# Hybrid decoder layer on eight cores: attention in units of eight heads instead of four, between the convolution's matmuls

**Profile.** How to read it: one execution, slowest core, us unless ns; L and a number is a source line. 1 busy time by engine, 2 the same in 40 slices (tenths; PEclk the granted TensorE clock), 3 DMA queues, 4 the chain that set the end, 5 groups by cost and what they waited for, 6 DMA issues and landing times.

```text
span 1827.2 us, 29485 instructions; the slowest of 8 cores (1825.8 to 1827.2 us)
## 1 busy us (share of the span) xinstructions
PE 1796.1 (98%) x10384; PEld 944.2 (52%) x10384; DVE 717.5 (39%) x1854; ACT 457.2 (25%) x1124; POOL 164.3 (9%) x191
## 2 busy tenths in 40 slices
PE   5999999999999999999999999999999999999997
PEld 2465654554554555555444444456655555544443
DVE  0000376766766666444222121222222222246766
ACT  0111244554555554111111111111111111004321
POOL 3000000000000000000000000000000000004432
PEclk9999999999999999999999999999999999999999
DMA  9940525302302202322245444446444444476733
GB/s 145 169 78 1 90 40 110 48 17 32 48 8 41 47 1 48 55 41 35 50 83 84 73 70 75 83 75 105 72 66 69 70 70 70 100 166 204 222 127 115
DMA packets 41276, 141.76 MB, mean 78 GB/s; under 512 B 5872, under 2 KB 9456, under 8 KB 38128
## 3 DMA queue, kind: packets, MB, share of 16 engines
q0 software_dynamic: 27440, 97.36, 33.1%
q1 hardware_dynamic: 13696, 42.51, 7.9%
HBM read 218.72 MB, written 22.42 MB: 132 GB/s over the span
## 4 chain that ended last, share of the span: by engine, by line
PE 98%; DMA 1%; DVE 0%; issue 0%; POOL 0%; DVEq 0%; ACT 0%; ACTq 0%; POOLq 0%
PE ps L442 26%; PE ps L453 26%; PE ps L348 14%; PE ps L461 13%; PE ps L481 13%; PE ps L358 2%; PE ps L402 2%; DMA RING<-w 1%; PE ps L415 1%; PE ps L375 1%; PE ps L320 1%; POOL XT L785 0%; DVE RING L757 0%; PE ps L390 0%; PE ps L384 0%
## 5 line engine op out<-in xcount | busy, mean ns | idle before, releaser
L442 PE MATMUL ps<-XT,RING 128*128 128x512 bf16 (+2 forms) x2560 | 494.2, 347 | 0.0
L453 PE MATMUL ps<-XT,RING 128*128 128x512 bf16 (+2 forms) x2560 | 483.7, 347 | 0.0
L453 PEld LDWEIGHTS ps<-XT,RING 128*128 128x128 bf16 x2560 | 250.5, 98 | 220.1
L442 PEld LDWEIGHTS ps<-XT,RING 128*128 128x128 bf16 x2560 | 241.8, 98 | 207.5 <-issue 13.2
L720 DVE SCALAR_TENSOR_TENSOR SCR<-SCR,ps 128x512 f32<-128x512 f32 (+2 forms) x80 | 48.6, 608 | 481.4 <-PE ps L461 481.4
L781 POOL DMA_DIRECT2D RING<-w x140 | 74.5, 539 | 1256.9 <-PE ps L442 533.9
L348 PE MATMUL ps<-XT,RING 128*128 128x512 bf16 (+2 forms) x768 | 147.6, 355 | 20.4 <-DMA RING<-w 13.8
L512 ACT ACTIVATE SCR<-SCR,nm 128x257 f32<-128x257 f32 (+1 forms) x272 | 133.9, 494 | 93.6 <-DVE nm L640 86.9
L570 ACT ACTIVATE SCR<-ps 128x512 f32<-128x512 f32 (+2 forms) x80 | 42.7, 534 | 426.1 <-PE ps L453 426.1
L640 DVE CUSTOM_DVE_ANT_0 SCR<-ps,negd,nsnk 128x256 f32<-128x256 f32 (+1 forms) x256 | 106.6, 472 | 61.9 <-PE ps L375 56.9
L461 PE MATMUL ps<-QA,RING 128*128 128x512 bf16 (+2 forms) x640 | 130.7, 347 | 0.0
(11 more groups left out here) (125 smaller groups left out, 1373.9 us busy)
## 6 DMA issues: line engine op xcount, KB each, us to landing
RING<-w POOLq DMA_DIRECT2D x140, 512.0 KB, 6.5
y<-RING SPq DMA_DIRECT2D x16, 1024.0 KB, 4.9
XT<-x SPq DMA_DIRECT2D x18, 512.0 KB, 5.7
XT<-xt POOLq DMA_DIRECT2D x8, 512.0 KB, 24.5
YC<-w POOLq DMA_DIRECT2D x8, 512.0 KB, 44.4
YC<-x SPq DMA_DIRECT2D x16, 256.0 KB, 6.5
QA<-x SPq DMA_DIRECT2D x16, 256.0 KB, 6.6
XT<-wo POOLq DMA_DIRECT2D x2, 2048.0 KB, 31.3
```

What stands on the lines that cost most here:

```text
L442: ins = e.matmul(bank(b)[:, 0:w], lhsT=slot(i)[:, kc, :], rhs=xcut(n)[:, kc, :], start=kc == 0, stop=kc == 15)
L453: ins = e.matmul(bank(b)[:, 0:w], lhsT=slot(i)[:, kc, :], rhs=xcut(n)[:, kc, :], start=kc == 0, stop=kc == 15)
```

**Old kernel.**

- median of 3 runs: 1828.3 us
- lowest: 1828.17 us
- the profiled execution's own time: 1828.7 us
- its span on the slowest core: 1827.2 us (all cores 1825.8 to 1827.2)
- TensorE (PE) busy: 1796.1 us, 98% of the span
- VectorE (DVE) busy: 717.5 us, 39%
- ScalarE (ACT) busy: 457.2 us, 25%
- GpSimd (POOL) busy: 164.3 us, 9%
- chain that ended last: PE 98%, DMA 1%

**Reference program.**

```python
def short_conv(u, prev, conv_w):
    L = u.shape[1]
    u_pad = jnp.concatenate([prev.astype(u.dtype), u], axis=1)
    y = conv_w[0] * u_pad[:, 0:L]
    for tap in range(1, CONV_W):
        y = y + conv_w[tap] * u_pad[:, tap:tap + L]
    return y, u_pad[:, -(CONV_W - 1):]

def sink_window_attend(q, k, v, delta, valid, sinks):
    s = jnp.einsum('...qkgd,...skd->...kgqs', q.astype(jnp.float32), k.astype(jnp.float32)) * (HEAD_DIM ** -0.5)
    s = s - alibi_slopes()[:, :, None, None] * delta
    s = jnp.where(valid, s, NEG)
    sink = sinks.astype(jnp.float32).reshape(N_KV_HEADS, GROUP)[:, :, None, None]
    m = jnp.maximum(jnp.max(s, axis=-1, keepdims=True), sink)
    p = jnp.exp(s - m)
    denom = jnp.sum(p, axis=-1, keepdims=True) + jnp.exp(sink - m)
    return jnp.einsum('...kgqs,...skd->...qkgd', p / denom, v.astype(jnp.float32)).astype(q.dtype)

def hybrid_layer(x, conv_prev, attend_fn, w_in, conv_w, w_conv_out, w_attn_out, w_out, ln_g, ln_b):
    proj = jnp.einsum('bld,de->ble', x, w_in)
    gb, gc, h, z_c, q, k, v, z_a, gate_c, gate_a = jnp.split(proj, SPLIT_OFFSETS, axis=-1)
    conv_out, conv_state = short_conv(gc * h, conv_prev, conv_w)
    y_c = jax.nn.silu(z_c) * gb * conv_out
    o, k_state, v_state = attend_fn(q, k, v)          # window of 128, 16 heads of 64, 4 KV heads
    y_a = jax.nn.silu(z_a) * o
    merged = (jax.nn.sigmoid(gate_c) * jnp.einsum('blc,cd->bld', y_c, w_conv_out)
              + jax.nn.sigmoid(gate_a) * jnp.einsum('bla,ad->bld', y_a, w_attn_out))
    out = jnp.einsum('bld,de->ble', merged, w_out)
    return layer_norm(ALPHA * x + out, ln_g, ln_b), k_state, v_state, conv_state
```

**Modification.** A unit now has all eight heads of one tile and one half of the KV heads, 34 units in all. One gap holds PV of the unit before and the scores of the next, and one gap later in the same round (after part 3, or after part 1 of the last cut) holds both halves of the transposes. Scores take four banks (3 to 6), and the transposes write into the first two of them; PV fills one whole bank; the convolution's parts rotate over three banks. The buffers of exponentials, transposed P and u are single. The taps become an item of their own (ct), after part 2, that ends with the multiplication by gb out of PSUM; what is left of ce comes after part 3. The weights of the convolution (from the second block on) and the sample caches are loaded in quarters, each issued when the convolution has come so far. The two stores that keep the old cache rows no longer wait for attention. Cut from the diff below: renamed constants and tables, the sample units' matmuls, and the same renaming of banks at ScalarE's copies.

```diff
@@ -22,8 +22,7 @@
 NRING = 8
 HALVES = [(0, 1), (2, 3, 4)]
 
-UNITS = [(0, j, rp) for j in range(2) for rp in range(2)] + [(16, j, sp) for j in range(2) for sp in range(2)] + \
-        [(t, j, rp) for t in range(1, 16) for j in range(2) for rp in range(2)]
+UNITS = [(1, 0), (1, 1), (2, 0), (2, 1), (0, 0), (16, 0), (16, 1), (3, 0), (3, 1), (0, 1)] + [(t, j) for t in range(4, 16) for j in range(2)]
 
 
 def head(j, half, r):
@@ -56,19 +55,25 @@
                 w += [("c", c, n, part)]
                 if part == 0:
                     w += [("cg", c, n)]
+
+                if part == 0 and (n < 4 or c < 2):
+                    w += [("pv", unit(g - 1))] if unit(g - 1) else []
+                    w += [("s", unit(g))] if unit(g) else []
+                    g += 1
                 if part == 1:
                     w += [("cu", c, n)]
+                    if n < 4 or c < 2:
+                        w += [("n", unit(g - 1))] if unit(g - 1) else []
+                    elif unit(g - 1):
+                        w += [("pt", unit(g - 1))]
+                if part == 2:
+                    w += [("ct", c, n)]
                 if part == 3:
                     w += [("ce", c, n)]
-
-                if part in (0, 2) and (n < 4 or part == 0):
-                    w += [("n", unit(g - 1))] if unit(g - 1) else []
-                    w += [("pv", unit(g - 3))] if unit(g - 3) else []
-                    w += [("s", unit(g))] if unit(g) else []
-                    g += 1
-                if part in (1, 3) and (n < 4 or part == 3):
-                    w += [("pt", unit(g - 2))] if unit(g - 2) else []
-    assert g - 3 >= nu
+                    if n < 3 or c < 2:
+                        w += [("pt", unit(g - 1))] if unit(g - 1) else []
+    w += [("pv", unit(g - 1))]
+    assert g == nu
...
@@ -163,17 +169,19 @@
...
-        tbuf = [SCR[:, 0:1040].rearrange("p (i s) -> p i s", i=4), SCR[:, 1040:2080].rearrange("p (i s) -> p i s", i=4)]
-        Pn = SCR[:, 2080:2592].bitcast(BF16).rearrange("p (i s) -> p i s", i=4)
-        PTs = [SCR[:, 2592 + 512 * i:3104 + 512 * i].bitcast(BF16).rearrange("p (a b s) -> p a b s", a=2, b=2) for i in range(2)]
-        ubuf2 = [SCR[:, 3616 + 514 * i:4130 + 514 * i] for i in range(2)]
-        ubuf = [b_[:, 2:514] for b_ in ubuf2]
+        tbuf = SCR[:, 0:2080].rearrange("p (i s) -> p i s", i=8)
+        P = SCR[:, 2080:3104].bitcast(BF16).rearrange("p (i s) -> p i s", i=8)
+
+        PT = SCR[:, 3104:4128].bitcast(BF16).rearrange("p (c a b s) -> p c a b s", c=2, a=2, b=2)
+
+        ubuf2 = SCR[:, 4128:4642]
+        ubuf = ubuf2[:, 2:514]
...
@@ -265,8 +273,11 @@
...
+
+        QUARTERED = range(8, 40)
+
         def ring_ready(e, i):
-            e.wait_ge(d_w[i % NRING], 16 * (i // NRING + 1))
...
@@ -285,7 +295,9 @@
...
-        BS, BPT, BPV = (4, 5), 6, 7
+        BS, BPV = (3, 4, 5, 6), 7
+
+        CB = {it: (ORD[it] - 1) % 3 for it in WORK if it[0] == "c"}
 
...
@@ -360,74 +372,82 @@
...
                 elif kind == "s":
                     u = it[1]
-                    t, j, h_ = u
+                    t, j = u
                     n = CUT_OF[t]
-                    take(BS[0], (v_t, 4 * o_))
-                    take(BS[1])
+                    take(BS[0], (v_t, 8 * o_))
+                    for b in BS[1:]:
+                        take(b)
                     e.wait_ge(a_k, ORD[("k", j, n)])
                     e.wait_ge(a_q, q_cnt[1])
                     e.wait_ge(v_q, q_cnt[0])
                     if t < 16:
                         k0 = max(t - 1, 0) * 128
-                        for ri in range(2):
+                        for rp in range(2):
+                            for ri in range(2):
+                                for half in range(2):
+                                    hs = slice(half * 64, half * 64 + 64)
+                                    ins = e.matmul(bank(BS[2 * rp + half])[:, ri * 256 + unit_lo(u):ri * 256 + 256],
+                                                   lhsT=qT[hs, 4 * j + 2 * rp + ri, t * 128:(t + 1) * 128],
+                                                   rhs=kT[hs, j, k0:(t + 1) * 128], start=True, stop=True)
...
                     ins.then_inc(p_s, 1)
                 elif kind == "pt":
                     u = it[1]
-                    b = take(BPT, (a_pt, o_))
-                    e.wait_ge(d_id, 48)
-                    e.wait_ge(v_n, 4 * ORD[("n", u)])
-                    for half in range(2):
-                        for blk in range(1 if u[0] == 0 else 0, 2):
-                            for ri in range(2):
-                                c0 = ((half * 2 + blk) * 2 + ri) * 128
-                                ins = e.transpose(bankb(b)[:, c0:c0 + 128], Pn[:, half * 2 + ri, blk * 128:(blk + 1) * 128], identb[:])
-                    ins.then_inc(p_pt, 1)
+                    e.wait_ge(d_id, 16)
+                    e.wait_ge(v_t, 8 * ORD[("s", u)])
+                    for rp in range(2):
+                        b = take(BS[rp], (a_pt, 2 * (o_ - 1) + rp + 1))
+                        e.wait_ge(v_n, 8 * (o_ - 1) + 4 * (rp + 1))
+                        for half in range(2):
+                            for blk in range(1 if u[0] == 0 else 0, 2):
+                                for ri in range(2):
+                                    c0 = ((half * 2 + blk) * 2 + ri) * 128
+                                    ins = e.transpose(bankb(b)[:, c0:c0 + 128], P[:, 4 * rp + half * 2 + ri, blk * 128:(blk + 1) * 128], identb[:])
+                        ins.then_inc(p_pt, 1)
                 elif kind == "pv":
                     u = it[1]
-                    t, j, h_ = u
+                    t, j = u
                     b = take(BPV, (a_pv, o_))
-                    P = PTs[UN[u] % 2]
-                    e.wait_ge(a_pt, ORD[("pt", u)])
+                    e.wait_ge(a_pt, 2 * o_)
                     e.wait_ge(a_v, ORD[("v", t)])
-                    if t < 16:
-                        for blk in range(1 if t == 0 else 0, 2):
+                    for rp in range(2):
+                        Pt = PT[:, rp]
+                        c_ = 256 * rp
+                        if t < 16:
+                            for blk in range(1 if t == 0 else 0, 2):
+                                for half in range(2):
+                                    g = 2 * j + half
+                                    ins = e.matmul(bank(b)[half * 64:half * 64 + 64, c_:c_ + 256], lhsT=vT[:, t - 1 + blk, g * 64:(g + 1) * 64],
+                                                   rhs=Pt[:, half, blk, :], start=blk == 0 or t == 0, stop=blk == 1, tile_position=(0, half * 64))
...
@@ -435,9 +455,7 @@
                     i = R_CONV + 4 * c + part
                     ce = ORD[("ce", c, n)]
                     ring_ready(e, i)
-                    b = take(part, [(a_cg, ce), (v_cu, ORD[("cu", c, n)]), (v_s2, ce), (v_s1, ce)][part])
-                    if part == 1 and n == 4:
-                        free[b] = [(v_cu, ORD[("cu", c, n)])]
+                    b = take(CB[it], [(a_cg, ce), (v_cu, ORD[("cu", c, n)]), (v_s2, ce), (v_s1, ce)][part])
                     for kc in range(16):
                         ins = e.matmul(bank(b)[:, 0:w], lhsT=slot(i)[:, kc, :], rhs=xcut(n)[:, kc, :], start=kc == 0, stop=kc == 15)
                     ins.then_inc(p_c, 1)
@@ -503,34 +521,30 @@
                         e.activation(out=qT[:, b_, o:o + w], in_=bank(XB[it])[:, 0:w], func=AF.Identity, bias=0.0,
                                      scale=qscale[:, b_:b_ + 1]).then_inc(a_q, 1)
                 elif kind == "s":
-                    u = it[1]
-                    k, lo = UN[u] % 2, unit_lo(u)
-                    if o_ > 2:
-                        e.wait_ge(v_n, 4 * (o_ - 2))
-                    for i in range(4):
-                        e.wait_ge(v_t, 4 * (o_ - 1) + i + 1)
-                        e.activation(out=tbuf[k][:, i, lo:257], in_=tbuf[k][:, i, lo:257], func=AF.Exp, scale=-1.0, bias=nm[:, k, i:i + 1],
-                                     accum_out=den[:, k, i:i + 1]).then_inc(a_e, 1)
+                    lo = unit_lo(it[1])
+                    if o_ > 1:
+                        e.wait_ge(v_n, 8 * (o_ - 1))
+                    for i in range(8):
+                        e.wait_ge(v_t, 8 * (o_ - 1) + i + 1)
+                        e.activation(out=tbuf[:, i, lo:257], in_=tbuf[:, i, lo:257], func=AF.Exp, scale=-1.0, bias=nm[:, i:i + 1],
+                                     accum_out=den[:, i:i + 1]).then_inc(a_e, 1)
                 elif kind == "pt":
-                    u = it[1]
-                    P = PTs[UN[u] % 2]
-                    e.wait_ge(p_pt, o_)
-                    if o_ > 2:
-                        e.wait_ge(p_pv, o_ - 2)
-                    src = bankb(BPT).rearrange("p (a b s) -> p a b s", a=2, b=2)
-                    b0 = 1 if u[0] == 0 else 0
```

(113 more changed lines are left out.)

79 lines of the change are left out of this document (39 added, 40 removed).

**Effect.** Change in run time: -0.36%.

The changed kernel takes 1821.68 us (median; 1828.71 us for the kernel before beside it), a ratio of 0.9964 with a 95% interval of 0.9949 to 0.9978: some 7 us less, a small gain that lies clear of the noise. Some executions fall into a slower state of the chip with a lower granted clock (three of the seven of the kernel before, 1882 to 2195 us), and the ratios leave these out. It was 555.52 us (202.51 to 758.03) and is 548.93 us (202.02 to 750.95); 6.6 of the 7.2 us by which the profiled span fell lie in this stage.

What follows compares the result with a forecast made beforehand. The prediction took TensorE to bound the convolution stage: 1828.3 us, less 12 for fewer switches, plus 8 for stalls on banks, gives 1824, stated as 1823 because the stalls may be smaller; range 1814 to 1833 us.

Steps and rivals of the forecast that it cites:

- switches between convolution, PV and scores: Convolution stage, TensorE: no matmul goes away, only switching does; a gap of PV and scores lasts 0.67 us.
- The saving: Convolution stage, TensorE: each merged pair of gaps saves 0.33 us, merged transposes perhaps 0.03; 12 us over 34 pairs.
- merged transposes: Convolution stage, TensorE: joining the transposes saves perhaps 0.03 us for each merged pair.
- the two points that it names: TensorE's convolution stage, 475.02 to 544.76: one round of one convolution block, read as 69.78 us.
- The waits: Three banks for four: 256-column round's part 1 stalls about 1 us, six times, plus first two blocks; some 8 us back.
- The first two blocks: Start of the convolution stage: about 2 us more of stalls, beside the six of about 1 us.
- the line of the first projections: Waits list of the kernel before: no stall of TensorE outside this line, so TensorE is the convolution stage's limit.
- taken off by judgement: Whole kernel: the terms sum to 1824 us; stalls, the least certain term, may be smaller, so 1823 was said.
- What was rightly left out: Convolution stage: loads in quarters, paced by the convolution, cost TensorE nothing, since it waits for no weights there.
- The strongest way to a slower end: VectorE's chain longer, every round waits for bank or P: 1 us each, about 1850 us; slower by over 2% 0.05.
- the 15 us forecast: 512-column round, VectorE: scores, scalings and taps before part 2's bank is freed fit in about 15 us.

**Why the prediction was right.**

**What the time was spent on.** The forecast of 1823 us rested on TensorE being the limit in the convolution stage, and on switches between convolution, PV and scores as the only thing that could go. The kernel takes 1821.7 us, and the main cause is the one named: the same matmuls run with fewer changes of tile shape. The convolution and the transposes use the whole array (128 x 128), PV uses halves of its columns (128 x 64), the scores halves of its rows (64 x 128). For eight heads the kernel before changes shape six times (to PV, to the scores and back, twice), the changed kernel three times, and a round became 0.33 us shorter, 0.11 us a change. The order alone was tested: with the changed kernel's eight PV and eight score matmuls in a gap run as four of PV, four of the scores, four of PV, four of the scores, two changes more in each gap, the kernel took 1829.5 us, 7.8 more than the changed one and 1.0007 times the kernel before. Its convolution stage is 8.0 us longer; 6.9 of them lie in the gaps themselves (1.33 us instead of 1.10) and 1.1 in a longer wait ahead of PV in two rounds, so the order accounts for nearly the whole gain. More and shorter runs of one shape show no such cost: eight transposes between convolution groups take 0.45 us and sixteen 0.90. Where the time of a change goes is seen on the queue of weight loads. Its idle time in the kernel before (us in total, times, longest):

```profile
PEld ps L415 <- issue: 24.2, 64, 0.4
PEld ps L442 <- issue: 13.2, 63, 0.2
PEld ps L375 <- issue: 12.6, 60, 0.4
```

and in the kernel after, in the same order PV, convolution, scores:

```profile
PEld ps L434 <- issue: 12.3, 32, 0.4
PEld ps L460 <- issue: 11.1, 36, 0.8
PEld ps L389 <- issue: 6.4, 31, 0.4
```

PV's and the scores' share fell to a half, as the gaps did; the convolution's holds the restarts after the new waits too. Not all of this idle time is lost, since matmuls run meanwhile: of 0.42 us ahead of PV, 0.09 show in the pace (the group ahead of PV takes 3.55 us, one ahead of the transposes 3.46). The Trainium skill states in "TensorEngine Tiling (Array Packing)", section Key Properties, that a change of tiling mode, not of the tile alone, drains TensorE; this case's traces agree, with 0.2 to 0.4 us of standstill of the weight loads at such changes and, in the kernel before, none listed ahead of the transposes, which keep the mode (in the changed kernel four are, 1.6 us in all, where the transposes wait for the scaling of P in the first two blocks).

**The saving: 12 us forecast, 11.5 us measured.** The forecast took, for each merged pair of gaps, one old gap (0.67 us) and 0.09 us for the second slowed group ahead of PV, less 0.43 us for the extra columns in the gap that stays, and 0.03 us for merged transposes: 0.36 us in each of 34 pairs. The rounds show 0.33 us: 0.24 in the gap (2 x 0.67 against 1.10) and 0.09 ahead of it; the 0.03 us for merged transposes did not come, since 0.90 us is twice 0.45. Over 33 pairs it is 10.9 us. Added up from the start times of all matmuls of the stage in the two traces it is 11.5: 7.7 in the gaps, 3.4 in the groups ahead of them, and 0.4 since the first matmul of the convolution behind a gap takes 0.01 us longer than the others. One reading behind the forecast was slightly off without weight in the sum: between the two points that it names a block took 69.74 us and not 69.78.

**The waits: 8 us forecast, 6.2 us measured.** The forecast saw that with three rotating banks the convolution's part 1 in the 256-column round would wait for the multiplication by gb, and put it at 1 us in six blocks. TensorE's timeline of the kernel after, there:

```profile
526.31 2.76 PE L460 MATMUL ps<-XT,RING 128*128 128x384 bf16 x16
529.00 0.63 PE L434 MATMUL ps<-SCR,KV 128*64 128x256 bf16 x8
529.56 0.61 PE L389 MATMUL ps<-KV,QA 64*128 64x256 bf16 x8
530.11 9.72 PE L460 MATMUL ps<-XT,RING 128*128 128x384 bf16 x64
540.37 1.91 PE L460 MATMUL ps<-XT,RING 128*128 128x256 bf16 x16 [0.54 <-DVE SCR L716]
542.11 1.06 PE L419 MATMUL ps<-identb,SCR 128*128 128x128 bf16 x16
```

and VectorE's of the same round:

```profile
530.39 0.48 DVE L654 CUSTOM_DVE_ANT_0 SCR<-ps,negd,nsnk 128x256 f32<-128x256 f32 x1 [2.31 <-PE ps L389]
...
535.51 2.19 DVE L668 TENSOR_SCALAR SCR<-SCR,rden 128x256 bf16<-128x256 f32 x8 [0.18 <-DVE rden L663]
537.62 0.41 DVE L704 TENSOR_SCALAR SCR<-SCR,cwt 128x384 f32<-128x384 f32 x1
...
539.67 0.56 DVE L716 TENSOR_TENSOR SCR<-SCR,ps 128x384 f32<-128x384 f32 x1 [0.17 <-DVE SCR L712]
```

The chain was forecast to end 14.3 us after the round's start and ended after 13.9 (540.23); part 1 was forecast to be ready at 13.3 us and was at about 13.5. Right place, half the size as listed; the true price is 0.70 us a block, shown by giving this one part an idle score bank, which took the kernel to 1817.15 us. The first two blocks lose about 2.0 us, as forecast, to PV and transposes that wait for copies and for the scaling of P. TensorE's timeline of the kernel after, end of the first block:

```profile
270.04 0.38 PE L419 MATMUL ps<-identb,SCR 128*128 128x128 bf16 x4
270.82 0.38 PE L419 MATMUL ps<-identb,SCR 128*128 128x128 bf16 x4 [0.40 <-DVE SCR L668]
```

By start times these transposes take 1.01 us (270.04 to 271.05) instead of 0.45, the convolution's group ahead of them 1.93 instead of 1.75, and the one ahead of PV in the same round 2.00 instead of 1.84: 0.9 us in each of the two blocks, and 0.2 us once ahead of the scores of a sample unit.

**A term that was missing: 1.4 us.** The forecast said that the kernel before has no wait of TensorE outside the line of the first projections. That line is the z projection's too, and there TensorE waited 1.2 us by the list for the last convolution item; by start times, the group ahead took 3.12 us instead of 1.75, so the wait cost 1.4 us. The wait is gone from the list; the reason read from the code is that the bank that this projection begins with (3) now belongs to the scores, which are through by then, and no longer to part 3 of the convolution. The stage adds up: 11.5 + 1.4 - 4.2 - 2.0 = 6.7 us, against 6.6 measured. The mechanism was as forecast; the size was less sure than the time suggests. The forecast's terms gave 4 us less and the kernel takes 7 less, since the waits were put 2 us too high and a term of 1.4 us was missing. Another 1 us was taken off by judgement, in the right direction, and the stated range (1814 to 1833 us) would have held without any gain too.

**What was rightly left out.** With the loads whole and unpaced as in the kernel before, the convolution stage stayed at 548.90 us against 548.93. With the taps back behind part 3 the kernel took 1822.8 us and its stage 1.3 us more: that much the item of its own is worth. The stores that no longer wait for attention were not tested alone; the stage adds up without them. The strongest way to a slower end, a wait in every round, did not come about: no 512-column round waits for a bank or for P. There the multiplication by gb ended 15.2 us after the round's start (494.48 to 509.72), near the 15 us forecast, and the next group in that bank came only at 20.6 us (515.04). It is the 384-column round that is close: with PV moved to a gap of its own each 512-column round grows by 0.11 us, yet the kernel takes 1819.96 us, since the scores start 0.55 us earlier and VectorE's chain is in time.

**What to carry to other kernels.**

Where TensorE never waits and yet takes longer than its columns need, look at the changes of tile shape between neighbouring matmuls: order the work so that matmuls of one shape stand together, and count the changes, not the gaps or the waits that are fulfilled anyway. When a merge makes buffers rotate faster, find the shortest round in the schedule and lay the releasing engine's chain beside it, instruction by instruction; one idle bank there took off another 4.5 us where the merge had taken off 7. And price a wait by the pace of the stage with and without it, not by the list of waits alone.

**What the runs showed of the hardware.**

- A change of tile shape (between 128 x 128, 128 x 64 and 64 x 128) cost TensorE about 0.1 us here: two more of them in a gap took 0.23 us (1.33 against 1.10), one more in a round 0.11 us (16.02 against 15.91).
- Waits whose condition holds already cost nothing between matmuls of one shape here: eight more in a run of 48 matmuls left it at 10.37 us.
- A wait of 0.54 us in the list delayed the next group by 0.70 us (12.00 against 11.30 us).
